# One maximum instruction for both attention maps of a row

**Trace summary.** One profiled execution on the slowest core, in us unless ns is written; L12 is line 12 of the kernel. 1 busy time (PEld: TensorE's weight loads), 2 busy tenths in 40 slices (PEclk: granted clock), 3 DMA queues, 4 the chain that ended last, 5 costly groups with the idle time before them and its releaser, 6 DMA issues.

```text
span 1249.3 us, 16209 instructions
## 1 busy us (share of the span) xinstructions
PE 1240.8 (99%) x5885; PEld 1022.0 (82%) x5885; DVE 937.9 (75%) x1316; ACT 556.4 (45%) x961; POOL 141.4 (11%) x198
## 2 busy tenths in 40 slices
PE   9999999999999999999999999999999999999999
PEld 6878888887788888888887888888888888888887
DVE  5547786778987778754688778778679988879764
ACT  5436665666553324322345545445445333333330
POOL 2113223223300040000000000000000000000035
PEclk9999999999999999999999999999999999999999
DMA  7100120103375457332213553453569644363223
GB/s 274 35 17 16 58 60 19 38 23 106 127 261 177 144 188 267 119 117 86 100 65 129 170 175 123 160 173 112 176 240 363 218 158 167 102 236 102 101 95 141
DMA packets 110354, 169.75 MB, mean 136 GB/s; under 512 B 5806, under 2 KB 55875, under 8 KB 110276
## 3 DMA queue, kind: packets, MB, share of 16 engines
q1 hardware_dynamic: 110274, 168.72, 39.5%
q10 hardware_dynamic: 2, 0.00, 0.0%
HBM read 118.37 MB, written 50.33 MB: 135 GB/s over the span
## 4 chain that ended last, share of the span: by engine, by line
PE 89%; DVE 5%; ACT 3%; issue 2%; DMA 1%; SPq 0%; POOL 0%; ACTq 0%; DVEq 0%
PE bank L2301 81%; PE bank L2443 2%; PE bank L2422 2%; PE bank L2381 1%; DVE slot_lo L1504 1%; DMA x_tile<-in_x 1%; DVE c L2201 1%; DVE pair_lo L2095 1%; PE bank L2372 1%; PE bank L2658 1%; DVE small L1587 1%; DMA gate_store<-out_tile 1%; PE bank L2319 0%; ACT slot_hi L1022 0%; ACT prob L1067 0%
## 5 line engine op out<-in xcount | busy, mean ns | idle before, releaser
L2301 PE MATMUL bank<-o_hi,s_lo 128*128 128x512 f32 (+1 forms) x452 | 175.0, 387 | 0.0
L2301 PE MATMUL bank<-o_hi,s_hi 128*128 128x512 f32 (+1 forms) x452 | 175.0, 387 | 0.0
L2201 DVE TENSOR_TENSOR c<-bank,c 128x512 f32<-128x512 f32 x112 | 75.7, 688 | 35.6 <-PE bank L2301 33.9
L2301 PE MATMUL bank<-featT_hi,pair_hi 128*128 128x512 f32 x256 | 99.9, 390 | 0.7 <-DVE c L2201 0.6
L2301 PE MATMUL bank<-o_lo,s_hi 128*128 128x512 f32 (+1 forms) x260 | 100.3, 386 | 0.0
L2301 PE MATMUL bank<-featT_lo,pair_hi 128*128 128x512 f32 x256 | 99.6, 389 | 0.0
L2301 PE MATMUL bank<-featT_hi,pair_lo 128*128 128x512 f32 x256 | 99.6, 389 | 0.0
L2301 PEld LDWEIGHTS bank<-o_hi,s_hi 128*128 128x128 f32 x452 | 84.9, 188 | 17.5
L2301 PEld LDWEIGHTS bank<-o_hi,s_lo 128*128 128x128 f32 x452 | 84.9, 188 | 17.2
L1472 ACT ACTIVATE s_hi<-s_raw 128x2048 fp32r<-128x2048 f32 x28 | 53.7, 1917 | 94.6 <-DMA s_raw<-u_store 94.6
L1448 ACT ACTIVATE c<-c 128x512 f32<-128x512 f32 x64 | 39.9, 624 | 118.8 <-DVE c L2201 118.8
(11 more groups left out here) (283 smaller groups left out, 3158.0 us busy)
## 6 DMA issues: line engine op xcount, KB each, us to landing
s_raw<-u_store SPq DMA_DIRECT2D x28, 1024.0 KB, 5.6
pair_raw<-in_w_mlp_in SPq DMA_DIRECT2D x16, 1024.0 KB, 5.9
u_store<-s_tile SPq DMA_DIRECT2D x64, 256.0 KB, 2.1
o_raw<-in_w_mlp_out SPq DMA_DIRECT2D x16, 1024.0 KB, 8.3
u_store<-u_tile SPq DMA_DIRECT2D x48, 256.0 KB, 2.4
gate_store<-out_tile SPq DMA_DIRECT2D x32, 256.0 KB, 2.6
gate_raw<-in_w_in SPq DMA_DIRECT2D x8, 1024.0 KB, 5.4
raw<-in_w_in SPq DMA_DIRECT2D x12, 512.0 KB, 4.8
```

The lines of the kernel that those rows point to most:

```text
L2201: nc.vector.tensor_tensor(out[:], psum, other[:], ALU.add).then_inc(up_sum, 1)
L2301: mm = nc.tensor.matmul(out, a, b, start=start and i == 0, stop=stop and i == len(steps) - 1, skip_group_check=onto)
```

**Starting point.**

| what | before |
|---|---|
| time, median of 3 runs (all) | 1250.93 us (1250.3, 1250.93, 1252.01) |
| span of the profiled execution, first to last instruction | 1249.3 us |
| TensorE busy | 1240.8 us, 99% |
| VectorE busy | 937.9 us, 75% |
| ScalarE busy | 556.4 us, 45% |
| GpSimd busy | 141.4 us, 11% |
| granted TensorE clock, mean | 1.000 |
| row maxima (line 1587) | 64 instructions, 278 to 1224 ns, started from 77.4 to 294.6 us |
| TensorE busy from 75 to 180, 180 to 235, 235 to 302 us | 104.05, 54.74, 66.03 us |

**Task.**

```python
def diff_attention(q, k, v, lam):
    """q, k: (B, S, H, 2, d); v: (B, S, H, 2d); lam: scalar.
    out = (softmax(q1 k1^T/sqrt d) - lam * softmax(q2 k2^T/sqrt d)) v, causal."""
...
    def one_block(args):
        q_blk, start = args
        s = jnp.einsum('bhcqd,bhckd->bhcqk', q_blk, kh).astype(jnp.float32) * scale
        q_pos = start + jnp.arange(BLOCK_Q)
        mask = k_pos[None, :] <= q_pos[:, None]
        s = jnp.where(mask, s, NEG_BIG)
        p = jax.nn.softmax(s, axis=-1)
        w = p[:, :, 0] - lam * p[:, :, 1]
        return jnp.einsum('bhqk,bhke->bhqe', w.astype(vh.dtype), vh)
...
def reference(...):
        h = rms_norm(x, norm1_g[l])
        proj = jnp.einsum('bsd,dc->bsc', h, w_in[l])
...
        a = diff_attention(q, k, v, lam)
...
        x = x + jnp.einsum('bsd,de->bse', merged, w_o[l])
        h2 = rms_norm(x, norm2_g[l])
        u = jnp.square(jax.nn.relu(jnp.einsum('bsd,df->bsf', h2, w_mlp_in[l])))
        x = x + jnp.einsum('bsf,fd->bsd', u, w_mlp_out[l])
```

**Change tried.** The two reductions of a row become one over a view of three dimensions (partition, map, column) that writes both maxima at once. For rows of 640 columns and more the view spans all four banks as two maps of up to 1024 columns; for shorter rows it spans the two banks of the row. Both exponentials of a row now wait for this one instruction.

```diff
--- before.py
+++ after.py
@@ -1062,7 +1062,7 @@
             def exponential(c, u):
 
                 n = (tile_of(u) + 1) * P
-                act.wait_ge(max_ready, 2 * u + c + 1)
+                act.wait_ge(max_ready, u + 1)
                 wait(act, w_tok_ready, u)
                 nc.scalar.activation(prob[c][:, 0:n], score_view(u, c),
                                      ACT.Exp, bias=neg_max[u % 2][:, c:c + 1],
@@ -1581,11 +1581,13 @@
                 nc.vector.tensor_tensor(diagonal, diagonal, mask[:].unsqueeze(1).to_broadcast([P, 2, P]),
                                         ALU.add).then_inc(masked, 1)
 
-            def row_max(c, u):
-
+            def row_max(u):
+
+                n = (tile_of(u) + 1) * P
+                both_maps = (bank[:, 0:4, :].rearrange("p (c h) n -> p c (h n)", c=2) if tile_of(u) >= 4 else
+                             bank[:, 2 * (u % 2):2 * (u % 2) + 2, :])[:, :, 0:n]
                 dve.wait_ge(masked, u + 1)
-                nc.vector.tensor_reduce(neg_max[u % 2][:, c:c + 1],
-                                        score_view(u, c), AX.X, ALU.max, negate=True).then_inc(max_ready, 1)
+                nc.vector.tensor_reduce(neg_max[u % 2], both_maps, AX.X, ALU.max, negate=True).then_inc(max_ready, 1)
 
             def coefficients(u):
 
@@ -1640,8 +1642,7 @@
                             late_rest(p)
                 if g < ROWS:
                     mask_diagonal(g)
-                    row_max(0, g)
-                    row_max(1, g)
+                    row_max(g)
                 if g in POOL_W_ROWS:
                     n = POOL_W_ROWS.index(g) + 1
                     split_lo(x_w(n), n % 2, x_slot)
```

**Outcome.** New time over old: 1.0038, so close to no change.

| kernel | median (range), runs | against before |
|---|---|---|
| before | 1250.75 us (1250.3 to 1252.01), 5 | |
| after | 1255.74 us (1255.48 to 1256.1), 5 | ratio 1.0038, 95% interval 1.0026 to 1.0050 |

The account below looks back on a forecast made before the run. TensorE, busy for 99% of the span, was taken to bound the kernel. Delays of 3.85 us in four rows plus about 0.35 us in tighter neighbours gave +4.2 us, so 1255.1 us, range 1253.2 to 1256.3.

Parts of the forecast that it names:

- What bounds the kernel: Whole kernel: TensorE is busy for 99% of the span, so a time counts only if TensorE waits for it.
- The price of the joint instruction: VectorE in the attention rows: the joint reduction takes 2.29 us for 1024 columns and 2.02 us for 896.
- The delay of the first exponential: ScalarE in the attention rows: the first exponential moves back by about 1.06 us (1024 columns) and 0.93 us (896).
- Which rows pay: Four attention rows where TensorE already waited for the exponential: the whole delay lands on TensorE, 3.85 us.
- the tighter neighbours: Attention rows where the joint reduction ends 0.2 us after the exponential's old start, with slack near that: about 0.35 us.
- The way to the other side: Attention rows: earlier low-half splits shorten TensorE's waits, slack hides delayed exponentials; 1250.2 us; chance of within 0.2%: 0.10.

**Why the prediction was right, and what it mis-sized.**

(A row is one head and 128 query tokens; the rows are numbered 0 to 31.) The main cause of the 4.99 us is the later release of the first exponential in the rows where TensorE already waited for the exponentials. With the two old reductions kept and only that exponential made to wait for both, the kernel took 1256.11 us, 5.08 us over before; with the joint reduction in four rows alone it took 1255.10 us, 4.07 us over before.

- **What bounds the kernel.** The prediction said that TensorE is full and that a time counts only if TensorE waits for it. That held: its busy time was 1240.8 us before and 1240.3 us after, the 1.6 us that VectorE saved did not shorten the kernel, and TensorE's idle time from 75 to 302 us went from 2.17 to 6.60 us, 4.43 us more.
- **The price of the joint instruction.** It was put at 2.29 us for two times 1024 columns and 2.02 us for two times 896, from the step of 0.133 us that 128 more columns cost in the old reductions. Measured: 2.292 and 2.024 us. The maximum of PSUM data runs at about 1.04 ns a column whether one or two results come out. The Trainium skill, "VectorE: DVE Perf Modes", section "The perf-mode tier table (the rule you actually need)", lists `tensor_reduce` at 1x only for any operand in PSUM. The slope here agrees, as it stays at 1.04 to 1.05 ns a column from 128 to 2 x 1024 columns.
- **The delay of the first exponential.** It was put at 0.93 us for 896 columns and 1.06 us for 1024. In the 1024-column row before the last scores it starts 2.32 us after the reduction begins, where it was 1.26 us: 1.06 us.
- **Which rows pay.** The prediction counted four rows (12, 13, 28 and 30) in which TensorE already waited for the exponential, 3.85 us. With the joint reduction in those four rows alone, TensorE fell behind in just four steps of 0.94, 0.93, 0.94 and 1.04 us, 3.85 us in the trace and 4.07 us in the timed runs. In all four, VectorE splits weights (`slot_lo`) just ahead of the mask. Row 12 in the timeline of the kernel before:

```profile
151.04 2.36 DVE L1504 TENSOR_TENSOR slot_lo<-raw,slot_hi 128x1024 fp32r<-128x1024 f32 x2 [0.74 <-ACT slot_hi L1022]
153.32 0.42 DVE L1581 TENSOR_TENSOR bank<-bank,mask 128x256 f32<-128x256 f32 x1
153.78 2.09 DVE L1587 TENSOR_REDUCE small<-bank 128x1 f32<-128x896 f32 x2
...
157.30 0.50 PE L2422 MATMUL bank<-kT_hi,qT_hi 64*128 64x512 f32 x2 [0.17 <-ACT prob L1067]
```

So the maxima come late and the exponentials right before TensorE needs them. That these splits use up the slack is read from the order in the trace; moving them was not tried.

- **The step that was mis-sized: "the tighter neighbours".** The prediction meant rows without a wait, where the joint reduction ends about 0.2 us after the old start of the exponential and the slack is about as small. It did not name them and put them at 0.35 us together. With the joint reduction in the other 28 rows the kernel took 1251.92 us, 0.89 us over before (interval from 0.25 us under to 2.0 us over). In the traces of the kernels before and after, rows 15 and 29 fit this description and give 0.28 and 0.22 us, 0.50 us together. Rows 11 and 27 fit it too and add nothing of their own, as the wait behind the next row swallows their 0.09 us. Rows 1 and 31 are in no term of the sum: ScalarE already waited for the maximum there, TensorE did not yet wait for the exponential, and they give 0.13 and 0.29 us. That makes 0.92 us where 0.35 was put. In row 1 the second exponential ended at 84.42 us and the scores of row 3 started at 84.56; now it ends at 84.93 and they start at 85.07. In row 15 the copy of the transposed tile on ScalarE hid most of the delay, but what came through (exponentials 0.26 us later) met a slack close to nothing at the scores of row 16. In row 31 no scores follow, but the next products need a bank that the first exponential must have read. That was done at 295.96 us and they started at 296.87 before; it is done at 301.66 and they start at 301.81 now:

```profile
296.87 0.48 PE L2301 MATMUL bank<-featT_hi,slot_hi 128*128 128x512 f32 x1
```

```profile
301.47 0.19 ACT L1067 ACTIVATION_READ_ACCUMULATOR prob<-bank,small 128x1 f32 x1
301.81 0.47 PE L2302 MATMUL bank<-featT_hi,slot_hi 128*128 128x512 f32 x1
```

- **What remains.** The attention rows give 4.55 us in the traces. The other 0.37 us between the profiled executions is there at the first scores, before the first row maximum is taken. In the trace after TensorE waits 1.1 us once, at 14.42 us, for the first splits of the weights (`v_w_hi`, ScalarE), which it did not before. The kernel with four joint rows lacks this wait, has one of 0.5 us for another tile at 7.58 us, and is 0.41 us apart at the first scores; the kernel with the other 28 rows joint waits 0.3 us for `v_w_hi` and is 0.11 us apart. Whether the change has any part in this start is open: runs of the kernel before differ among themselves by 0.9 to 1.7 us.
- **The way to the other side.** Earlier low-half splits were to shorten TensorE's waits of 1.1 and 0.3 us for them, down to a time of 1250.2 us. They hardly did: 1.1 and 0.2 us were left. The 1.1 us are two waits, at 309.63 and 318.95 us before, when the last row maximum (294.6 us) was long over. The other, just before the scores that follow row 30, fell from 0.34 to 0.15 us, far less than the 1.06 us by which the exponential came later there.

The time of 1255.74 us lies within the range of 1253.2 to 1256.3 us. The mechanism and its four rows held; the sum of 4.2 us was 0.8 us short, of which rows 1, 15, 29 and 31 are 0.57 us (0.92 against 0.35) and the rest is open.

The Trainium skill, "VectorE: DVE Perf Modes", section "Rules for kernel authors", says of chained VectorE operations: "Minimize op *count*, not sems". For VectorE's own time this case agrees, 1.6 us for 32 instructions, 50 ns for each one saved; for the kernel the measurement decides against it, since the first of the two results was wanted 0.93 to 1.06 us earlier.

**What to carry to other kernels.**

Two instructions on one engine that feed two consumers in turn are a pipeline, and joining them delayed the first consumer by almost the whole second instruction (1.06 us of 1.22 us here). Before joining, look for the places where the bounding engine already waits for that consumer, even by a quarter of a microsecond, for there the delay is paid in full; then look at the rows with no wait but little slack, and at the first and last rows of the stage, since not all of these are in the list of waits. Where the instruction count matters elsewhere, the joint form can be kept in the rows with slack. Here it was kept in 28 of 32 rows for 0.89 us, which the runs could not tell from nothing; by the traces rows 1, 15, 29 and 31 would have to be left out too, which was not tried.

**What the runs showed that was not expected.**

Hardly any of the delay came back. The kernel after lost 2.17 us between the scores at 140.23 and 184.44 us, and in the next 73 us, where all rows have slack, it regained only 0.11 us (2.65 to 2.54 us). With TensorE full (54.74 of 55 us busy from 180 to 235 us before), the slack of VectorE and ScalarE gives TensorE nothing to catch up with.

Through ScalarE's fixed order the change also moves work that has nothing to do with the maxima. The copy of the second map's output part (`o_part`) stands between the two exponentials, so it moves with the first, and VectorE's wait for it grew from 3.7 us in 12 places to 14.7 us in 24. This was the largest increase in the list of waits, and none of it shows on TensorE: its listed waits grew by the 4.4 us for the exponentials and by the 1.1 us at the start, and no other grew.
